# The first feed-forward block's loads in another order on SyncE's queue

**Trace summary.** How to read it: one execution, slowest core, us unless ns; L and a number is a source line. 1 busy time by engine, 2 the same in 40 slices (tenths; PEclk the granted TensorE clock), 3 DMA queues, 4 the chain that set the end, 5 groups by cost and what they waited for, 6 DMA issues and landing times. The chain is left out here.

```text
span 1697.5 us, 23318 instructions
## 1 busy us (share of the span) xinstructions
PE 1581.4 (93%) x9786; PEld 1381.6 (81%) x9786; DVE 804.5 (47%) x1027; ACT 606.7 (36%) x790; POOL 609.1 (36%) x453
## 2 busy tenths in 40 slices
PE   6999999989898899799797999799988999999997
PEld 4879797877787899799797999688867788888886
DVE  4543344342684636346363465859988321121122
ACT  4434333231342313223132233477774411222222
POOL 2131221212132424334243343344475354454443
PEclk8999999999998999899898999999999999999999
DMA  9333424223124334333332242122122223233322
GB/s 335 94 100 100 115 63 124 75 75 100 50 63 112 102 85 114 86 93 107 96 109 82 75 130 69 50 75 73 55 72 81 93 92 98 86 98 100 99 81 81
DMA packets 200348, 160.69 MB, mean 95 GB/s; under 512 B 7234, under 2 KB 193972, under 8 KB 200244
## 3 DMA queue, kind: packets, MB, share of 16 engines
q1 hardware_dynamic: 199856, 159.08, 31.2%
q10 hardware_dynamic: 388, 0.12, 0.0%
HBM read 157.08 MB, written 2.10 MB: 94 GB/s over the span
## 5 line engine op out<-in xcount | busy, mean ns | idle before, releaser
L688 POOL TENSOR_TENSOR w_lo<-raw,w_hi 128x512 fp32r<-128x512 f32 x264 | 373.0, 1445 | 668.6 <-ACT w_hi L1359 668.6
L757 PE MATMUL duo<-a_hi,w_hi 128*128 128x512 f32 (+1 forms) x944 | 300.0, 366 | 22.8 <-DVE a_lo L1955 15.7
L763 PE MATMUL duo<-a_hi,w_lo 128*128 128x512 f32 (+1 forms) x944 | 296.8, 363 | 0.0
L760 PE MATMUL duo<-a_lo,w_hi 128*128 128x512 f32 (+1 forms) x944 | 296.3, 362 | 0.0
L700 POOL TENSOR_TENSOR ring_lo<-raw_quarter,ring_hi 128x512 fp32r<-128x512 f32 (+1 forms) x108 | 142.0, 1318 | 248.5 <-ACT ring_hi L1615 248.5
L757 PEld LDWEIGHTS duo<-a_hi,w_hi 128*128 128x128 f32 x944 | 161.3, 192 | 59.3 <-issue 27.7
L1359 ACT ACTIVATE w_hi<-raw 128x2048 fp32r<-128x2048 f32 x66 | 126.2, 1913 | 225.0 <-PE duo L763 219.3
L760 PEld LDWEIGHTS duo<-a_lo,w_hi 128*128 128x128 f32 x944 | 160.1, 191 | 28.0
L763 PEld LDWEIGHTS duo<-a_hi,w_lo 128*128 128x128 f32 x944 | 160.0, 191 | 27.8
L1615 ACT ACTIVATE ring_hi<-raw_quarter 128x512 fp32r<-128x512 f32 (+1 forms) x108 | 65.7, 610 | 177.5 <-PE duo L1175 135.0
L2301 DVE SCALAR_TENSOR_TENSOR xres<-duo,mod,xres 128x512 f32<-128x512 f32 (+1 forms) x97 | 55.1, 609 | 143.4 <-PE duo L1175 143.3
(11 more groups left out here) (356 smaller groups left out, 3267.8 us busy)
## 6 DMA issues: line engine op xcount, KB each, us to landing
mod_ring<-in_w_mod_dram SPq DMA_DIRECT2D x80, 512.0 KB, 5.5
raw<-in_ffn_w_dram SPq DMA_DIRECT2D x64, 512.0 KB, 4.4
raw_quarter<-in_ffn_w_dram SPq DMA_DIRECT2D x60, 512.0 KB, 3.8
raw<-in_gla_w_in_dram SPq DMA_DIRECT2D x24, 512.0 KB, 4.6
mod_start<-in_w_mod_dram SPq DMA_DIRECT2D x8, 1024.0 KB, 12.7
raw<-in_lru_w_in_dram SPq DMA_DIRECT2D x16, 512.0 KB, 4.6
raw<-in_gla_w_out_dram SPq DMA_DIRECT2D x8, 512.0 KB, 5.0
raw<-in_lru_w_out_dram SPq DMA_DIRECT2D x8, 512.0 KB, 4.0
```

The source lines that it names most:

```text
L688: pool.tensor_tensor(w_lo[b][:, k:k + 2], raw[b][:, k:k + 2], w_hi[b][:, k:k + 2].bitcast(F32), ALU.subtract).then_inc(lo_ready, 1)
L757: pe.matmul(tile_out(ps, t, part, n), wh, act_hi[:, k, s:s + n], start=opens, stop=False, skip_group_check=True)
L760: pe.matmul(tile_out(ps, t, part, n), wh, act_lo[:, k, s:s + n], start=False, stop=False, skip_group_check=True)
L763: mm = pe.matmul(tile_out(ps, t, part, n), wl, act_hi[:, k, s:s + n], start=False, stop=last, skip_group_check=True)
```

**Old kernel.**

| what | before |
|---|---|
| median time, 3 runs | 1701.33 us |
| the profiled execution's own time | 1699.44 us |
| its span | 1697.5 us |
| TensorE matmuls (PE), busy | 1581.4 us, 93% of the span |
| VectorE (DVE), busy | 804.5 us, 47% |
| GpSimd (POOL), busy | 609.1 us, 36% |
| ScalarE (ACT), busy | 606.7 us, 36% |
| mean DMA traffic | 95 GB/s |
| modulation pieces: loads, size, median from issue to landing | 80, 512 KB, 5.5 us |
| FFN quarters (`raw_quarter`): loads, size, median from issue to landing | 60, 512 KB, 3.8 us |

**Computes.**

```python
m_l = (silu(c) @ w_mod[i] + b_mod[i])          # 1024 -> 6 * 1024, latent tokens
m_c = (silu(c_ctx) @ w_mod[i] + b_mod[i])      # the same map, context tokens
sh1, sc1, g1, sh2, sc2, g2 = split(m_l, 6)     # and likewise for m_c
...
f = rmsnorm(x, norm_ffn_g[i]) * (1.0 + sc2) + sh2
x = x + g2 * ((silu(f @ w1) * (f @ w3)) @ w2)  # 1024 -> 2816 -> 1024
```

**Change tried.** In the first FFN's program on SyncE's queue, the two modulation pieces that stood behind the loads of the unit after a `w2` group now stand behind the first of that group's four loads; for the last group, the pieces that stood behind all its loads do. The pieces, their number and their order among themselves stay. TensorE's wait for `c11_taken` ahead of a `w2` tile, which guards the reuse of an accumulator, is put only at a group's first two tiles, and its count is one higher for the second tile of a group that follows a `w1` unit.

```diff
@@ -612,13 +612,15 @@
                         for n in range(4):
                             half_load(u + (n,), ffn_w2[0, rows_, 256 * n:256 * (n + 1)])
+                            if n == 0:
+                                section_pieces(4 * pairs[-1] + 6 if u[1] else 8)
                     else:
                         w = (ffn_w1 if u[0] == "w1" else ffn_w3)[0]
                         for k in range(2):
                             half_load(u + (k,), w[k * 4 * P:(k + 1) * 4 * P, 256 * u[1]:256 * (u[1] + 1)])
                         m = 2 * u[1] + (u[0] == "w3")
-                        section_pieces(2 * m + 2)
-                section_pieces(46)
+                        if m not in (3, 6, 10, 14, 18):
+                            section_pieces(2 * m + 2)
@@ -1179,8 +1181,9 @@
                 name = ("w2", 0, group, t)
                 lo_wait(pe, ("w2", group, t))
                 duo_wait(name)
-                if W1_BEFORE[("w2", group)]:
-                    pe.wait_ge(c11_taken, W1_BEFORE[("w2", group)])
+                before = W1_BEFORE[("w2", group)] + (t > 0 and UNITS[UNITS.index(("w2", group)) - 1][0] == "w1")
+                if t < 2 and before:
+                    pe.wait_ge(c11_taken, before)
```

**Forecast.** The prediction took TensorE to bound the first feed-forward block. It summed 43 us of waits and 15 us of clock to 58 us, off 1701 us about 1643 us; it predicted 1644 us, between 1636 and 1658.

**After the run.** The edit saved 3.4% of the run time.

The changed kernel takes 1644.58 us, the median of 4 runs (1642.70 to 1644.90), against 1702.17 us for the kernel before beside it (4 runs): a ratio of 0.9663, 95% interval 0.9646 to 0.9680, so 57.6 us less (54.5 to 60.3).

A forecast was written before the change was run, and what follows sets the result against it.

The forecast's parts named there:

- The waits for the pieces go, all of them: First feed-forward block, w2 groups 0 to 4: all five pairs of TensorE's waits for modulation weights should go, 43.1 us.
- The queue had first to get rid of all four w2 loads and both loads of the next unit: Loads said to hold back the piece TensorE needs at 588.03 us; it leaves the queue only at 590.84.
- The waits are worth 43 us, the clock another 15: First feed-forward block: 43 us from ended modulation waits plus 15 us from regained clock, 58 us together.
- the clock's term: Clock lost to TensorE's idle time at the five w2 groups: estimated at 3 us each, 15 us together.
- The two terms: The forecast's sum: 43 us of modulation waits and 15 us of clock.
- What the wait hid is little: Hidden units' last rows are split by 593.09 us, 5 us after TensorE stopped; the slot's matmuls and first rows fill that.
- The narrowed wait on c11_taken costs nothing: TensorE's changed wait ahead of w2 tiles: it is for old events, so costs nothing.
- The strongest way to the other side: Second w2 load lands late, ScalarE blocks, each group's third tile waits some 13 us: 1707 us; slower given 0.03.

**Why the prediction was right.**

I had forecast 1644 us in a range of 1636 to 1658, and measured were 1644.6 us. The main cause of the gain is the place of two modulation loads on SyncE's in-order queue. In the old order they stood behind the second load of the unit after the `w2` group, and that load could leave only when a buffer came free whose last piece is split as TensorE ends the unit before the group. So the pieces left 2.8 us after TensorE had come to need them (590.84 against 588.03 us), landed 5.5 us later, and TensorE stood still in each of five `w2` groups. With the pieces moved ahead, the ten waits of 43.1 us were gone from the trace. The stretch of the five groups was 55.2 us shorter, and the whole span 54.8 us.

**The waits for the pieces go, all of them.** Right. In the second group the pieces left 15.1 us before their use, where I had counted some 15, and no wait for them is left.

**The queue had first to get rid of all four w2 loads and both loads of the next unit.** Right as a description, but only the last two loads mattered, which the prediction did not tell apart. With the pieces behind the fourth `w2` load the kernel took 1645.5 us, the same as with them behind the first; between the next unit's two loads it took 1666.8 us, with 13.7 us of waits.

**The waits are worth 43 us, the clock another 15.** The gain was 57.6 us, and the waits' 43.1 us are gone from the trace; the clock's term was too large. In the kernel before, TensorE worked at the lower level for 24.5 us behind the five waits. Half of that, 12.3 us, and the waits make 55.4 us, against the 55.2 us by which the stretch of the five groups fell. My 3 us for each group came from the mean of a 50 us stretch, 0.90, which gives 5 us, less a guess for the slow time that fell into the idle time. More than half of it did, and there a slow clock costs nothing: counted, it cost 2.0 to 2.3 us in groups 1 to 4 and 3.7 us in group 0. So it is partly luck that the forecast came within 1 us: the measured gain itself is known only to 54.5 to 60.3 us.

The two terms are not independent either, which the sum took for granted. With the idle time filled by matmuls and the loads in their old order, the kernel took 1693.5 us, so the clock alone gave back 8.7 us and not 12.3. The second piece still landed 1.6 us after the first, and after the faster matmuls of the first piece TensorE only waited longer for it (0.96 against 0.56 us in the second group).

The Trainium skill tells of this loss of clock: its page "TensorE: Matmul & The Clock Gate", section "HAM oscillation — how this bites in real kernels", says that a wait for a transfer can bring the array back to half its rate, so that the matmuls behind the wait begin slow. The trace agrees: the granted clock was 0.50 from 592 to 600 us, around the restart at 596.34, and 1.00 with the wait filled.

**What the wait hid is little.** Right, and closer than it looked: the last split of the hidden units ends 1.1 us before TensorE reads it, and no new wait appears.

**The narrowed wait on c11_taken costs nothing.** Right: alone, in the old order, it gave a ratio of 1.0003 (0.9991 to 1.0014).

**The strongest way to the other side,** a late second `w2` load behind pieces that wait for the earlier slot, which was to cost more than the old waits (1707 us), did not come. That load now leaves at 562.74 us in the second group, behind the pieces at 561.31, and no `w2` tile of these groups waits for its weights.

**What to carry to other kernels.**

On a queue that issues in program order, a load waits for the buffers of all the loads ahead of it. Sort the loads by when they are needed and by what frees their buffers, and look above all for a load that stands behind one whose buffer comes free only late in the waiting engine's own work. Here moving the two pieces before both loads of the next unit was enough (1645.5 us), before the second of them alone was not (1666.8 us), and moving them further ahead brought no more (1644.6 us). The Trainium skill's page "Perfetto Trace Analysis", section "Optimization Strategy", reads the same gap coming back on the engine that should be saturated as a possible lack of buffers; here five such gaps of 7 to 9.5 us came from the order of the loads, and went with no buffer added. To price the clock that an idle stretch costs, do not take the mean clock of a long stretch around it (5 us for each group here): count the work at the lower level behind the restart and take half of it (2.0 to 3.7 us). Filling the idle stretch with work, in a run of its own, shows how much of this comes back while the loads stay late.

**What the runs showed that I had not expected.**

Short waits cost clock as well, and not evenly. With the pieces between the next unit's two loads, waits of 1.84 and 0.95 us left the clock at 1.00 in one group, while waits of 1.87 and 0.94 us were followed by 0.66 and then 0.50 in another, after the matmuls had begun again. From one `w2` group to the next, the first took 3.1 us longer than in the changed kernel (101.1 against 98.0), the second 4.7 us longer (102.7 against 98.0). The clock fell in four of the five groups, in group 0 behind two waits of only 0.89 us. What decides whether it falls stays open. In the sum of five groups the clock took 8.6 us by subtraction behind 13.7 us of waits, a larger share than in the kernel before, where it took 12.3 us behind 43.1 us.
